# Two table fetches a group apart, and the mixers' logarithms and masks moved ahead in the order of work

### Which function is being tuned?

```python
def stick_breaking_attention(q, k, v):             # in blocks of 128 queries
    z = jnp.einsum('bhqd,bhkd->bhqk', q_blk, k) * scale
    causal = k_pos[None, :] < q_pos[:, None]
    log_not = jnp.where(causal, jax.nn.log_sigmoid(-z), 0.0)
    after = lax.cumsum(log_not, axis=3, reverse=True) - log_not
    w = jnp.where(causal, jnp.exp(jax.nn.log_sigmoid(z) + after), 0.0)
    return jnp.einsum('bhqk,bhkd->bhqd', w, v)

def one_chunk(xc):                                 # peer_ffn, 128 tokens
    q = (xc @ w_query).reshape(C, PEER_HEADS, 2, PEER_KEY_DIM)
    s = jnp.einsum('chpd,hpnd->chpn', q, subkeys)
    s1, i1 = lax.top_k(s[:, :, 0], 16)
    s2, i2 = lax.top_k(s[:, :, 1], 16)
    top_s, top_c = lax.top_k(sums_of_all_pairs(s1, s2), 16)
    idx = i1[top_c // 16] * 128 + i2[top_c % 16]
    gate = jax.nn.softmax(top_s, axis=-1)
    act = gelu(jnp.einsum('chkd,cd->chk', u_tbl[idx], xc))
    return jnp.einsum('chk,chkd->cd', gate * act, v_tbl[idx])

h = h + conv_or_attention(rmsnorm(h)); h = h + peer_ffn(rmsnorm(h))   # per layer, then a final rmsnorm
```

### What was edited?

GpSimd fetches the first table's rows of group K before the second table's rows of group K-1, from K = 2 on; the first such group and the last one alternate row by row. TensorE's combining matmuls move one slot later with them (none in slot 2, one more at the end), and the second table's expert numbers get a third buffer. On ScalarE the diagonals of group K-1 stand around the GELU of group K, and in the attention's slots the logarithms stand ahead of both. On VectorE the exponent's masks go ahead of the expert search, and the coefficients and the chunk's sum behind it; in the attention the coefficients also go behind the mixer's slot.

```diff
@@ -437,7 +437,7 @@
         picked = sb("picked", [P, 2, TOPK])
         expert_f = sb("expert_f", [P, TOPK])
         expert = [sb(f"expert{b}", [P, TOPK], U32) for b in range(2)]
-        expert_v = [sb(f"expert_v{b}", [P, TOPK], U32) for b in range(2)]
+        expert_v = [sb(f"expert_v{b}", [P, TOPK], U32) for b in range(3)]
         top = [sb(f"top{b}", [P, TOPK]) for b in range(2)]
         negmax = sb("negmax", [P, 2])
         gate = [sb(f"gate{b}", [P, TOPK]) for b in range(2)]
@@ -476,6 +476,10 @@
+        FIRST_LATE = GROUPS
+        LAST_GROUP = GROUPS * STEPS - 1
@@ -681,45 +685,67 @@
                 k = g * GROUP + j
                 nc.gpsimd.indirect_dma_start(
                     v_row[j], None, v_table,
-                    bass.IndirectOffsetOnAxis(ap=expert_v[n % 2][:, k:k + 1], axis=0)).then_inc(v_landed[j], 16)
-
-            def first_group():
-
-                early_weights_used(0)
-                pool.wait_ge(expert_ready, 1)
-                for j in range(GROUP):
-                    if j % 2 == 0 and j:
-                        early_weights_used(j)
-                    gather_u(0, 0, j)
-                for j in (6, 7, 0, 1, 2, 3, 4, 5):
-                    if j == 6:
-                        pool.wait_ge(first_near, 1)
-                        pool.sem_inc(slot_clear, 1)
-                        pool.wait_ge(expert_v_ready, 1)
-                    if j % 2 == 0:
-                        early_weights_used(U_SLOTS + j)
-                    gather_v(0, 0, j)
-
-            def gather_group(n, g):
-
-                K = GROUPS * n + g
+                    bass.IndirectOffsetOnAxis(ap=expert_v[n % 3][:, k:k + 1], axis=0)).then_inc(v_landed[j], 16)
+
+            def experts_of(K):
+
                 if K == 1:
                     pool.wait_ge(expert_ready, 2)
-                elif g == 0:
-                    pool.wait_ge(expert_ready, n + 2)
+                elif K % GROUPS == 0:
+                    pool.wait_ge(expert_ready, K // GROUPS + (2 if K else 1))
+
+            def second_experts_of(K):
+
+                if K % GROUPS == 0:
+                    pool.wait_ge(expert_v_ready, K // GROUPS + 1)
+
+            def first_row(K, j):
+
+                n, g = divmod(K, GROUPS)
+                if K:
+                    pool.wait_ge(dot_done, GROUP * (K - 1) + j + 1)
+                elif j % 2 == 0:
+                    early_weights_used(j)
+                gather_u(n, g, j)
+
+            def second_row(K, j):
+
+                n, g = divmod(K, GROUPS)
+                if j % 2 == 0:
+                    if K:
+                        pool.wait_ge(v_used, TWOS * (K - 1) + j // 2 + 1)
+                    else:
+                        early_weights_used(U_SLOTS + j)
+                        if j == V_SLOTS - 2:
+                            pool.wait_ge(first_near, 1)
+                            pool.sem_inc(slot_clear, 1)
+                gather_v(n, g, j)
+
+            def first_rows(K):
+                experts_of(K)
                 for j in range(GROUP):
-                    pool.wait_ge(dot_done, GROUP * (K - 1) + j + 1)
-                    gather_u(n, g, j)
-                if g == 0:
-                    pool.wait_ge(expert_v_ready, n + 1)
-                for j in range(GROUP):
-                    if j % 2 == 0:
-                        pool.wait_ge(v_used, TWOS * (K - 1) + j // 2 + 1)
-                    gather_v(n, g, j)
-
-            first_group()
-            for K in range(1, GROUPS * STEPS):
-                gather_group(K // GROUPS, K % GROUPS)
+                    first_row(K, j)
+
+            def second_rows(K):
+                second_experts_of(K)
+                for j in range(GROUP) if K else (6, 7, 0, 1, 2, 3, 4, 5):
+                    second_row(K, j)
+
+            first_rows(0)
+            second_rows(0)
+            first_rows(1)
+            experts_of(FIRST_LATE)
+            for j in range(GROUP):
+                second_row(FIRST_LATE - 1, j)
+                first_row(FIRST_LATE, j)
+            for K in range(FIRST_LATE + 1, LAST_GROUP):
+                first_rows(K)
+                second_rows(K - 1)
+            second_experts_of(LAST_GROUP - 1)
+            for j in range(GROUP):
+                first_row(LAST_GROUP, j)
+                second_row(LAST_GROUP - 1, j)
+            second_rows(LAST_GROUP)
         @block.tensor
@@ -971,10 +997,11 @@
                             last.then_inc(v_used, 1)
                     last.then_inc(v_used, 1)
-            def combine_pair(i):
-                for b in range(2):
-                    for g in range(GROUPS):
-                        combine(2 * i + b, b, g)
+            def combine_in_slot(K):
+
+                if K != FIRST_LATE:
+                    n, g = divmod(K if K < FIRST_LATE else K - 1, GROUPS)
+                    combine(n, n % 2, g)
             def transpose_subkeys(layer, quarters=range(2 * HEADS // 4)):
                 raw = weights_of("subkeys", layer).rearrange("p k n -> p (k n)")
@@ -1233,23 +1260,20 @@
             for c in range(CH):
                 for t in range(SLOTS):
-                    n = HEADS * (1 + c) + t // GROUPS
-                    combine(n, n % 2, t % GROUPS)
+                    combine_in_slot(SLOTS * (1 + c) + t)
                     mixer_slot(c, t)
-            first = (STEPS - HEADS) // 2
-            combine(2 * first, 0, 0)
+            first = SLOTS * (1 + CH)
+            combine_in_slot(first)
             query_pair(1, 2)
-            combine(2 * first, 0, 1)
+            combine_in_slot(first + 1)
             turn_pair(1, 2)
             score_pair(1, 2)
             query_pair(1, 3)
-            combine(2 * first + 1, 1, 0)
+            combine_in_slot(first + 2)
             turn_pair(1, 3)
             score_pair(1, 3)
-            combine(2 * first + 1, 1, 1)
-            for i in range(first + 1, STEPS // 2 - 1):
-                combine_pair(i)
-            combine_pair(STEPS // 2 - 1)
+            for K in range(first + 3, GROUPS * STEPS + 1):
+                combine_in_slot(K)
             assert taken[0] == len(fills) and halved[0] == len(halves)
@@ -1334,10 +1358,23 @@
             def weigh(n, b, g):
                 ks = slice(g * GROUP, (g + 1) * GROUP)
+                K = GROUPS * n + g
+                early = GROUP if K == LAST_GROUP else GROUP // 2
+                if K > FIRST_LATE:
+                    diagonals(K - 1, range(early))
                 act.wait_ge(dot_done, TOPK * n + ks.stop)
                 nc.scalar.activation(gelu[b][:, ks], dots[b][:, ks], ACT.Gelu).then_inc(gelu_done, 1)
-                act.wait_ge(coef_ready, GROUPS * n + g + 1)
-                for j in range(GROUP):
+                if K > FIRST_LATE and early < GROUP:
+                    diagonals(K - 1, range(early, GROUP))
+                if K < FIRST_LATE:
+                    diagonals(K, range(GROUP))
+
+            def diagonals(K, js):
+
+                n, g = divmod(K, GROUPS)
+                b = n % 2
+                act.wait_ge(coef_ready, K + 1)
+                for j in js:
                     k = g * GROUP + j
                     if (n, k) in ((STEPS - 1, TOPK - 2), (STEPS - 1, TOPK - 1)):
                         act.wait_ge(v_used, HEAD_TWOS * (n - 1) + HEAD_TWOS)
@@ -1444,14 +1481,12 @@
                     key_made(c, 1)
                 if t == 3:
                     key_made(c, 1, "turned")
-                if t in (3, 5, 7, 9) and (c, t) != (1, 9):
-                    if t == 5:
-                        if c == 1:
-                            heads_made(c, 0)
-                        keys_made(c)
-                        if c == 0:
-                            heads_made(c, 0)
-                    logs(c, (t - 3) // 2)
+                if t == 5:
+                    if c == 1:
+                        heads_made(c, 0)
+                    keys_made(c)
+                    if c == 0:
+                        heads_made(c, 0)
                 if c == 0:
                     if t == 3:
                         qry_made(c, 1)
@@ -1482,7 +1517,6 @@
                         pair_queried(0, 3)
                     heads_made(c, 2)
                     if c == 1:
-                        logs(c, 3)
                         pair_turned(0, 3)
                 if t == 10 and c == 0:
                     turned_subkeys(1, [1, 2])
@@ -1597,6 +1631,8 @@
                         else:
                             pair_scored(0, 1)
                     fetch_first(c, t)
+                    if t in (3, 5, 7, 9):
+                        logs(c, (t - 3) // 2)
                     weigh(n, n % 2, t % GROUPS)
                     if t % GROUPS == 0:
                         gates(n + 1, 1 - n % 2)
@@ -1620,6 +1656,7 @@
             for i in range(first + 1, STEPS // 2 - 1):
                 weigh_pair(i)
             weigh_pair(STEPS // 2 - 1, last=True)
+            diagonals(GROUPS * STEPS - 1, range(GROUP))
```

(32 more changed lines are left out.)

### What did one profiled run look like?

How to read it: one execution, slowest core, us unless ns; L and a number is a source line. 1 busy time by engine, 2 the same in 40 slices (tenths; PEclk the granted TensorE clock), 3 DMA queues, 4 the chain that set the end, 5 groups by cost and what they waited for, 6 DMA issues and landing times.

```text
span 1551.8 us, 13591 instructions
## 1 busy us (share of the span) xinstructions
PE 1022.2 (66%) x4216; PEld 468.1 (30%) x4216; DVE 1036.5 (67%) x2716; ACT 398.6 (26%) x920; POOL 974.7 (63%) x1041
## 2 busy tenths in 40 slices
PE   9998867655846767636675578777757674433344
PEld 8984412221213232212221234333212221111111
DVE  3367667775777485737776747377778777767673
ACT  1122132222222223222321232333223322212222
POOL 0067757776776664746666664477656767777772
PEclk9999888887967988877887888998979886777766
DMA  9699999999999999999999999999999999999996
GB/s 329 201 346 390 405 406 409 408 407 403 409 409 408 397 404 407 397 408 404 406 403 405 387 401 402 386 376 409 406 406 409 409 410 409 410 409 409 409 409 243
DMA packets 194637, 607.57 MB, mean 392 GB/s; under 512 B 17597, under 2 KB 44293, under 8 KB 194565
## 3 DMA queue, kind: packets, MB, share of 16 engines
q0 software_dynamic: 147456, 536.94, 87.3%
q1 hardware_dynamic: 46976, 69.73, 12.7%
q10 hardware_dynamic: 132, 0.04, 0.0%
HBM read 605.59 MB, written 1.05 MB: 391 GB/s over the span
## 4 chain that ended last, share of the span: by engine, by line
DMA 37%; POOL 17%; PE 16%; DVE 15%; issue 8%; ACT 6%; SPq 1%; DVEq 0%; POOLq 0%; ACTq 0%
DMA rows<-in_peer_u,expert 19%; DMA rows<-in_peer_v,expert_v 17%; POOL rows L682 9%; DVE rows L1820 8%; POOL rows L675 8%; PE sums L967 6%; PE banks L783 4%; PE banks L799 3%; DVE coef L1837 1%; ACT soft_diag L1346 1%; PE sums L792 1%; DMA h<-in_x 1%; DMA wring<-in_attn_w_q 1%; ACT L1364 1%; PE banks L792 1%
## 5 line engine op out<-in xcount | busy, mean ns | idle before, releaser
L967 PE MATMUL sums<-rows,soft_diag 128*64 128x512 f32 x2048 | 573.4, 714 | 455.4 <-ACT soft_diag L1346 455.2
L1820 DVE SCALAR_TENSOR_TENSOR rows<-rows,xn_near 128x1024 f32<-128x1024 f32 x512 | 612.6, 1219 | 253.0 <-DMA rows<-in_peer_u,expert 241.5
L682 POOL DMA_INDIRECT rows<-in_peer_v,expert_v x512 | 490.2, 958 | 293.5 <-PE sums L967 158.7
L675 POOL DMA_INDIRECT rows<-in_peer_u,expert x512 | 481.8, 941 | 258.8 <-issue 127.2
L967 PEld LDWEIGHTS sums<-rows,soft_diag 128*64 128x64 f32 x2048 | 160.5, 162 | 842.2 <-ACT soft_diag L1346 548.3
L1346 ACT ACTIVATE soft_diag<-stacked,coef 128x64 f32<-128x64 f32 x512 | 161.6, 343 | 375.7 <-DMA rows<-in_peer_v,expert_v 302.7
L1338 ACT ACTIVATE gelu<-dots 128x8 f32<-128x8 f32 x64 | 13.3, 208 | 448.6 <-DVE rows L1820 446.7
L799 PE MATMUL banks<-wring,xT 128*128 128x512 f32 x160 | 73.4, 609 | 3.0 <-DMA wring<-in_attn_w_q 3.0
L1885 DVE SCALAR_TENSOR_TENSOR soft_diag<-banks,soft_diag 128x512 f32<-128x512 f32 (+1 forms) x8 | 7.7, 958 | 97.1 <-ACT soft_diag L1367 97.1
L1837 DVE SCALAR_TENSOR_TENSOR coef<-gelu,gate_inv,gate 64x4 f32<-64x4 f32 x256 | 56.8, 222 | 18.9 <-ACT gelu L1338 15.1
L783 PE MATMUL banks<-xT,rows 128*128 128x128 f32 x448 | 51.1, 276 | 1.1 <-issue 0.6
(11 more groups left out here) (230 smaller groups left out, 957.3 us busy)
## 6 DMA issues: line engine op xcount, KB each, us to landing
wring<-in_w_kv SPq DMA_DIRECT2D x14, 1024.0 KB, 16.6
rows<-in_peer_u,expert POOLq DMA_INDIRECT x512, 15.0
rows<-in_peer_v,expert_v POOLq DMA_INDIRECT x512, 14.4
wkept<-in_peer_w_query SPq DMA_DIRECT2D x8, 1024.0 KB, 13.7
rows<-in_conv_w_in SPq DMA_DIRECT2D x7, 1024.0 KB, 12.0
wring<-in_peer_w_query SPq DMA_DIRECT2D x7, 1024.0 KB, 11.9
wring<-in_attn_w_q SPq DMA_DIRECT2D x7, 1024.0 KB, 16.5
wkept<-in_conv_w_out SPq DMA_DIRECT2D x4, 1024.0 KB, 12.8
```

Of the source, the lines that this page charges most:

```text
L675: nc.gpsimd.indirect_dma_start(u_row[j], None, u_table, bass.IndirectOffsetOnAxis(ap=expert[n % 2][:, k:k + 1], axis=0)).then_inc(u_landed ...
L682: nc.gpsimd.indirect_dma_start(v_row[j], None, v_table, bass.IndirectOffsetOnAxis(ap=expert_v[n % 2][:, k:k + 1], axis=0)).then_inc(v_land ...
L967: last = nc.tensor.matmul(sums[side * HP:(side + 1) * HP, half, :], diag[:, g * GROUP + j, :], v_row[j][:, half * 512:(half + 1) * 512], s ...
L1820: nc.vector.scalar_tensor_tensor(out=u_row[j], in0=u_row[j], scalar=1.0, in1=xn_near[:, :, :].rearrange("p a d -> p (a d)"), op0=ALU.mult, ...
```

### What were the times without the change?

| what | before |
|---|---|
| time, median of 3 runs | 1553.88 us (1553.73 to 1554.62) |
| the profiled execution's own time | 1553.52 us |
| its span | 1551.8 us, granted TensorE clock 0.831 |
| TensorE matmul busy | 1022.2 us (66%) |
| VectorE busy | 1036.5 us (67%) |
| ScalarE busy | 398.6 us (26%) |
| GpSimd busy | 974.7 us (63%) |
| moved by DMA | 607.57 MB, mean 392 GB/s |
| queue of the gathers | 536.94 MB, 87.3% of the 16 engines' span |
| queue of the weights | 69.73 MB, 12.7% |

### What did the forecast say?

From 155 us on the DMA transfers, at most 409 GB/s, were taken to set the pace. 1553.9 us minus 4.5 regained in dips plus 0.6 for start and end gave 1550.0 us, range 1546.0 to 1555.0.

### Did it help?

The kernel now needs 0.6% more time.

| what | before | after |
|---|---|---|
| time, median | 1553.98 us (8 runs) | 1563.1 us (1562.55 to 1564.64, 8 runs) |
| ratio to before, 95% interval | | 1.006 [1.0049, 1.0071] |
| span of the profiled execution | 1551.8 us | 1562.0 us |
| GpSimd waits for the matmuls, 860 to 1060 us | 35.6 us in 10 | 42.1 us in 12 |
| VectorE waits for the logarithms, whole span | 97.1 us | 24.1 us |

The account below looks back on a forecast made before the run.

Parts of the forecast that it names:

- the start as a small cost: First late group: waiting for the third head's experts before the second table's rows costs, with the end, about 0.6 us.
- 7.0 us to be won where the mean rate falls: Stretches 860 to 880, 880 to 900 and 1000 to 1020 us lack 7.0 us together against 409 GB/s.
- 4.5 us of it as regained: Some 4.5 of the 7.0 us come back; the rest hangs on weight blocks and the chunk-start norm.
- its chain: In the mixers' dips: earlier logarithms and slack for coefficients and diagonals bring matmuls sooner, so slots free sooner.
- fewer rows outstanding at the end: At the end, fewer rows are outstanding when the last slots free; with the start's wait about 0.6 us lost.
- The way to the other side: VectorE's masks or mixer work delay dots and fetches, or a late sum delays the norm: 1557 us; slower, chance 0.17.

Follow-up runs that it names:

- both ends undone: Changed kernel with GpSimd's start order as before and group 63's first rows in one go; ScalarE's, VectorE's and TensorE's new order kept: 1555.18 us, ratio 1.0008.
- logarithms and masks back: Against the changed kernel with GpSimd's start and end order undone: logarithms again behind the weighing, exponent's masks again behind the search: 1555.61 us, ratio 1.0011 to before.

### Why was the prediction wrong?

**Main cause.** The loss of 9.1 us (1563.1 against 1553.98 us) is GpSimd's new order at the start. With only that undone, and everything else of the change kept, the kernel took 1553.39 us. The larger part is one wait. GpSimd now waits for the third head's experts ahead of the second table's rows of group 1, though only the first table's rows of group 2 need them. Those second rows went out at 121.78 instead of 114.81 us, and the DMA share was 0.00 from 120 to 122 us, because no other fetch stood in the queue. With this wait kept and the alternation undone the kernel took 1560.53 us, so the wait costs 7.1 us and the row-by-row alternation 2.6. The wait alone, added to the kernel before, costs 4.8 us; why less than under the shift was not tested.

**Step that failed: the start as a small cost.** The forecast named this very wait and gave it 0.6 us together with the end, without a row to size it by. It measured 7.1 us. The alternation at the start stood in no term, and measured 2.6 us. The rows to size the wait stood in the trace of the kernel before:

```profile
114.81 0.94 POOL L682 DMA_INDIRECT rows<-in_peer_v,expert_v  x1 [1.77 <-PE sums L967]
...
121.36 0.17 DVE L1799 TENSOR_SCALAR expert<-expert_f 128x16 uint32<-128x16 f32 x1
```

The first of the second rows is issued at 114.81 us, and the experts that it would now wait for are written at 121.36 to 121.53. That is a delay of 6.7 us with only the eight first rows of the group ahead. The forecast let the transfers set the pace only from 155 us on, but in the kernel before they already ran at 400 to 410 GB/s from 100 to 115 us. The delay had to go into the sum in full.

**Step that failed: 7.0 us to be won where the mean rate falls.** The forecast took each shortfall of the mean DMA rate against 409 GB/s as time to be won, and 4.5 us of it as regained. Part of its chain came as said: VectorE's waits for logarithms fell from 97.1 to 24.1 us, and the dips filled, with 1.6 MB more moved from 860 to 1060 us, 3.9 us at full rate. The link after it did not: the slots were to come free sooner, but GpSimd's waits for the matmuls in that stretch went from 35.6 to 42.1 us. And the time didn't follow. Counted by rows landed, the changed kernel was 11.4 us behind the kernel before ahead of this stretch and 11.7 us behind after it: nothing of the 4.5 us came back.

With the start undone the same holds. 2.4 MB more than before were moved from 860 to 1060 us (5.9 us), but part was lost again in new dips elsewhere: 389 GB/s against 404 from 735 to 780 us, 391 against 406 from 1125 to 1165. By 1500 us 0.5 MB more had been moved (1.2 us), and the kernel was 0.6 us faster than before, an interval that touches no difference. So this pair alone does not show that filled dips are worth nothing; the next does. With both ends undone, putting logarithms and masks back lost 3.4 us of transfers by 1500 us and 0.4 us of time.

The trace says why. A gathered row is spread over the sixteen engines and is landed when the last has done its part; the trace has the time of each of the sixteen. One engine falls behind the other fifteen: in the kernel before it was 5.2 us behind at 800 to 820 us. Then came the dip of the mean, to a share of 0.38 at 1006 to 1008 us, and at 1020 to 1040 us the gap was 0.5 us: the fifteen had run out of work and waited for the one. In the changed kernel, with the dip filled, the gap at 1020 to 1040 us was 7.7 us. With both ends undone and logarithms and masks back, the dip is at 996 to 1000 us, down to a share of 0.07, about one engine's part of sixteen; this kernel took 0.4 us longer than the one without the dip. The lead of the fifteen is then waited out at the end: with both ends undone the share is 0.06 to 0.07 from 1524 to 1530 us while rows still land one per 1.25 us. In none of the eight kernels is there a moment from 220 to 1500 us in which no transfer runs. So a dip of the mean in which the engine that is behind still works costs nothing here. A standstill of all is another matter: in the kernel before with only the wait added, no transfer at all runs for 4.4 us from 119.1 us on, and the kernel took 4.8 us longer. Why one engine is behind stays open; the trace doesn't name the engines.

The Trainium skill, "DMA: Bandwidth & Descriptors", section "Why a DMA increments its semaphore by 16 and not by 1", says that a transfer's engines finish independently and that only the full count means that all of it has landed. The trace agrees: it has sixteen increments for each gathered row, up to 11.0 us apart from first to last in the kernel with both ends undone at 1513 to 1523 us, and ScalarE's diagonals start after the last.

**The end.** The forecast held that fewer rows outstanding at the end cost little. In the changed kernel the share falls to 0.07 from 1516 to 1520 us while GpSimd waits 9.1 us, which looks like the second half of the loss. It is not GpSimd's alternation: with it undone the kernel was 2.6 us slower (1565.67 us), with a wait of 11.2 us later on. By what was left to move at 1500 us (18.3 MB against 14.8, 8.6 us) the changed kernel should have ended 8.6 us after the one before; in the two profiled executions it ended 10.2 us after it. By rows landed it was already 11.0 us behind by 1490 us. So the end costs 1.6 us by the one count and nothing by the other, and the forecast was about right on it.

**The way to the other side.** The forecast's strongest risk was VectorE's new order. It wasn't that: all of VectorE's and ScalarE's new order is in the kernel of 1553.39 us. ScalarE's diagonals of the group before probably take part in the 2.6 us of the alternation, since they hold back a score while late rows land (a wait of 12.49 us on VectorE, and of 1.9 us without the alternation); no run separates this.

### What carries over to other kernels?

When a fetch order is shifted by a stage, write out the first groups by hand and put each wait directly ahead of the fetch that needs it: one wait placed a few lines early cost 7.1 us of 1560, because the queue was still short. When transfers bound a kernel, don't book a dip of the mean rate as time to be won. Look first at when rows land, and at the end of the trace for a tail in which the share stands at one engine's part and rows still land: then the slowest engine sets the pace, and a dip of the others is only their waiting for it. A stretch in which the share is 0.00 is lost for all.

### What did the runs show of the hardware?

The sixteen engines don't keep in step over a long stream. In the kernel before, the gap between the last engine and the next grew from 4.0 us at 1300 to 1320 us to 6.0 at 1480 to 1500, in a stretch without a mixer at 409 GB/s. At its end the share stands at 0.06 to 0.07 for about 6 us (1536 to 1542 us). With the mixers' dips filled and both ends undone the tail is longer: from 1523 us until new rows are issued at 1529.23 us, with landings until 1532.4.

Eight gathered rows of 0.5 MB ahead in the queue made the time from a row's issue to its diagonal 15.3 us, instead of 6.7 us with the two tables' rows alternating.
